# Rotary work between the projections, and all first modulation pieces requested at once

### What is the reference?

```python
def modulate(x, g, shift, scale):
    return rmsnorm(x, g) * (1.0 + scale) + shift
...
mp = jnp.split(silu_ctx @ mod_w[l] + mod_b[l], 6, axis=-1)
ms = jnp.split((silu_c @ mod_w[l] + mod_b[l])[:, None, :], 6, axis=-1)
hp = modulate(xp, norm1_g[l], mp[0], mp[1])
hs = modulate(xs, norm1_g[l], ms[0], ms[1])
...
a_q, a_k, a_v, b_qc, b_kvc, b_kr = jnp.split(h @ p['w_in'], ATTN_SPLITS, axis=-1)
a_q = rmsnorm(a_q.reshape(bsz, n, A_HEADS, 2, A_DQK), p['a_qk_g'][0])
a_k = rmsnorm(a_k.reshape(bsz, n, A_HEADS, 2, A_DQK), p['a_qk_g'][1])
b_q = (rmsnorm(b_qc, p['b_qa_g']) @ p['b_wq_up']).reshape(bsz, n, B_HEADS, B_DQK)
...
def axial_rope(x):
    ...
    x1, x2 = xf[..., :half], xf[..., half:]
    return jnp.concatenate([x1 * cos - x2 * sin, x1 * sin + x2 * cos], axis=-1).astype(x.dtype)
...
k_a = jnp.concatenate([ctx_a_k, axial_rope(a_k)], axis=1)
o_a = diff_attention(axial_rope(a_q), k_a, v_a, diff_lambda(p))
```

### Which lines change?

The six rotary jobs leave the end of the list: two run before the third group of projections (`ak`), one inside it, three after the first value job, where the last modulation pieces go too. Their order changes, GpSimd's cosine products and VectorE's sine products and sums go to matching places, and the sine product uses the buffer `bqc`. Of the first eight modulation pieces three stay in `raw`; the other five go to `modw` slots and are requested without a wait. The stream order of the late pieces shifts, and they are multiplied two places later between the projections. The vector table has a semaphore of its own, so the Silu no longer waits for the other tables, and the tokens are loaded second. The first weight `bqc01` is split in two chunks: ScalarE casts and VectorE subtracts the first, GpSimd does both for the second. The second weight is split after the norm on ScalarE. Two pieces of the attention stage are requested once `ak3` is done, the others after `va2`.

```diff
     names += numbered("N_aq", 4) + numbered("wq", 6) + numbered("kn", 4) + numbered("vb", 4)
-    names += numbered("N_bq", 4) + numbered("ak", 4) + numbered("N_bk", 4) + numbered("N_ak", 4) + numbered("va", 3)
-    names += numbered("rope", 6)
+    names += numbered("N_bq", 4) + ["rope0", "rope1", "ak0", "ak1", "rope2", "ak2", "ak3"]
+    names += numbered("N_bk", 4) + numbered("N_ak", 4) + ["va0", "rope3", "rope4", "rope5", "va1", "va2"]
     for u in range(len(UNITS) + 2):
         if u < len(UNITS):
...
     last = {}
-    stream = [("mod", (0, s, m)) for s in range(1) for m in range(MOD_PIECES)]
+    stream = [("mod", (0, 0, m)) for m in range(RAW)]
     early = [("split", "bqc01", "bqc1"), ("split", "bqc2kr", "bkr"), ("split", "kv01", "kv1"),
              ("split", "aq01", "aq1"), ("split", "aq23", "aq3"), ("plain", "wq012", "wq2"),
              ("plain", "wq345", "wq5"), ("plain", "wkv", "vb3"), ("split", "ak01", "ak1"),
              ("split", "ak23", "ak3"), ("split", "va_lo", "va2"), ("split", "va_hi", "va2")]
     for i, (kind, name, job) in enumerate(early):
         stream.append((kind, name))
-        if i < LATE_EARLY:
-            stream.append(("mod", (0, 1, i)))
+        if 0 <= i - 2 < LATE_EARLY:
+            stream.append(("mod", (0, 1, i - 2)))
         last[name] = JOB[job]
     stream += [("mod", (0, 1, i)) for i in range(LATE_EARLY, MOD_PIECES)]
     for i in range(4):
...
 def rope_targets(q_a, k_a, q_br, k_br):
     q, ke = slice(NPROMPT, NTOK), slice(2 * P, KEYS)
-    return [q_a[:, 0:2, q], q_a[:, 2:4, q], k_a[:, 0:2, ke], k_a[:, 2:4, ke], q_br[:, :, q], k_br[:, :, ke]]
+    return [q_a[:, 0:2, q], q_a[:, 2:4, q], q_br[:, :, q], k_br[:, :, ke], k_a[:, 0:2, ke], k_a[:, 2:4, ke]]
+ROPE_NORMS = (4, 4, 8, 12, 16, 16)
...
+            for pos in range(RAW):
                 load(pos)
-            finished(sp, JOB["va2"])
+            for i, name in enumerate(FIRST_MODS):
+                slot, use = WIDE_AT[name]
+                sp.dma_start(modw[:, slot, :], inp["wide_mods"][i]).then_inc(mod_in[slot], 16)
+            for pos in range(RAW, AT["wo0"]):
+                load(pos)
             for i, name in enumerate(CORE_MODS):
-                slot, use = CORE_AT[name]
-                if use > 1:
+                if i == 0:
+                    finished(sp, JOB["ak3"])
+                if i == 2:
+                    finished(sp, JOB["va2"])
+                slot, use = WIDE_AT[name]
+                if i >= MOD_SLOTS:
                     sp.wait_ge(mod_used, MOD_NO[BEFORE_IT[name]] + 1)
                 if i == len(CORE_MODS) - WO_KEPT:
                     for pos in range(AT["wo0"], AT["wo0"] + RAW):
                         load(pos)
-                sp.dma_start(modw[:, slot, :], inp["core_mods"][i]).then_inc(mod_in[slot], 16)
...
+            nlow = [1]
+            pos0 = AT["bqc01"]
+            pool.wait_ge(raw_in[pos0 % RAW], 16 * (pos0 // RAW + 1))
+            pool.wait_ge(mod_used, 5)
+            pool.tensor_copy(whi[:, 0, UNIT:], raw[:, pos0 % RAW, UNIT:]).then_inc(first_pool, 1)
+            pool.wait_ge(first_pool, 1)
+            pool.wait_ge(first_low, 1)
+            pool.wait_ge(hlo_ready, 2)
+            for i in range(2):
+                part = slice(UNIT + 512 * i, UNIT + 512 * (i + 1))
+                ins = pool.tensor_tensor(wlo[:, 0, part], raw[:, pos0 % RAW, part], whi[:, 0, part].bitcast(F32),
+                                         ALU.subtract)
+            ins.then_inc(lo_done, 1)
+            pool.wait_ge(hlo_ready, KC)
...
+            cosines(0)
+            cosines(1)
+            low_to("va_lo")
+            cosines(2)
             low_to("va_hi")
-            cos2 = ka("cos").unsqueeze(1).to_broadcast([P, 2, NLAT])
-            pool.wait_ge(katt_in, 16)
-            for i, tgt in enumerate(rope_targets(q_a, k_a, q_br, k_br)):
-                finished(pool, JOB[f"rope{i}"])
-                pool.tensor_tensor(tgt, tgt, cos2, ALU.mult).then_inc(cos_done, 1)
+            for i in range(3, 6):
+                cosines(i)
             pool.wait_ge(olo_ready, KC)
             pool.wait_ge(lo_done, SPLIT_NO["wo1"])
...
-            act.dma_start(vec[:, :], inp["vec"]).then_inc(tables_in, 16)
...
-            act.dma_start(x[:, :, :], inp["xT"]).then_inc(x_in, 16)
             act.dma_start(asq[:, 2, 0:256], inp["lam"]).then_inc(lam_in, 16)
-            act.wait_ge(tables_in, 48)
+            act.wait_ge(vec_in, 16)
             act.wait_ge(first_by_dve, 1)
...
-            act.wait_ge(first_by_dve, 3)
-            act.activation(lam[:, 2:4], lam[:, 0:2], ACT.Exp).then_inc(lam_exp, 1)
+            exp_and_log()
+            for kc in range(KC):
+                if kc >= SQS:
+                    act.wait_ge(sq_used, kc - SQS + 1)
+                if kc == SQS:
+                    act.wait_ge(first_by_dve, 3)
+                    act.activation(lam[:, 2:4], lam[:, 0:2], ACT.Exp).then_inc(lam_exp, 1)
...
+            pos0 = AT["bqc01"]
+            act.wait_ge(raw_in[pos0 % RAW], 16 * (pos0 // RAW + 1))
+            act.copy(whi[:, 0, 0:UNIT], raw[:, pos0 % RAW, 0:UNIT]).then_inc(hi_done, 1)
+            norm_hi(0)
             split_to("bqc2kr")
-            norm_hi(0)
             act.wait_ge(hlo_ready, KC)
             act.dma_start(katt[:, :], inp["katt"]).then_inc(katt_in, 16)
...
             def norm(phase):
+                if phase == 0:
+                    dve.wait_ge(hi_done, 1)
+                    dve.tensor_tensor(wlo[:, 0, 0:UNIT], raw[:, AT["bqc01"] % RAW, 0:UNIT],
+                                      whi[:, 0, 0:UNIT].bitcast(F32), ALU.subtract).then_inc(first_low, 1)
                 for kc in range(KC + AHEAD):
                     if kc < KC and phase:
                         scaled_x(kc)
...
                     (q_br[a:e, h // 2, :], q_br[a:e, h // 2, :], gq[a:e, 2:3], a, 0, NTOK)])
+            sin2 = ka("sin").unsqueeze(1).to_broadcast([P, 2, NLAT])
+            targets = rope_targets(q_a, k_a, q_br, k_br)
+            def rotary(i):
+                tgt = targets[i]
+                n = JOB[f"rope{i}"]
+                finished(dve, n)
+                tmp = bqc_flat[:, (i % 2) * 512:(i % 2 + 1) * 512].rearrange("p (a l) -> p a l", a=2)
+                took(dve.tensor_tensor(tmp, bk(n)[:, :].rearrange("p (a l) -> p a l", a=2), sin2, ALU.mult), n)
+                taken(dve, n)
+                dve.wait_ge(cos_done, i + 1)
+                dve.tensor_tensor(tgt, tgt, tmp, ALU.add).then_inc(roped, 1)
+            dve.wait_ge(katt_in, 16)
...
             for h in range(HEADS):
+                if h == 2:
+                    rotary(2)
                 taken(dve, JOB[f"ak{h}"])
                 i = len(releases)
...
                                           for ka_, kb_, ra, rb in ((0, 128, 0, 128), (256, 512, 128, 384))])
+            dve.wait_ge(rms_ready, 2 + len(RMS_ORDER))
+            for i in range(3, 6):
+                rotary(i)
...
                 wl = piece(wlo, name).rearrange("p (c k f) -> p c k f", k=kcs, f=P)
-                split_in(name)
+                if as_ready is hlo_ready:
+                    pe.wait_ge(first_low, 1)
+                else:
+                    split_in(name)
                 for c, job in enumerate(jobs):
+                    if as_ready is hlo_ready and c == 1:
+                        split_in(name)
                     dst = opened(job)[:, 0:NTOK]
                     for kc in range(kcs):
                         if as_ready is not None and c == 0:
...
                 ins.then_inc(jobs_done, 1)
-            pe.wait_ge(tables_in, 48)
             for m_ in range(MOD_PIECES):
                 mod_piece((0, 0, m_))
-                if m_ == 3:
+                if m_ == 1:
+                    pe.wait_ge(tables_in, 32)
                     norm_part(0, 0, KC)
             turn_mod(0, 0)
             late = [(0, 1, i) for i in range(MOD_PIECES)]
-            mod_piece(late[0])
-            mod_piece(late[1])
             pair("bqc01", [JOB["bqc0"], JOB["bqc1"]], hhi, hlo, as_ready=hlo_ready)
             pair("bqc2kr", [JOB["bqc2"], JOB["bkr"]], hhi, hlo)
+            mod_piece(late[0])
             pair("kv01", [JOB["kv0"], JOB["kv1"]], hhi, hlo)
+            mod_piece(late[1])
+            pair("aq01", [JOB["aq0"], JOB["aq1"]], hhi, hlo)
             mod_piece(late[2])
-            pair("aq01", [JOB["aq0"], JOB["aq1"]], hhi, hlo)
-            mod_piece(late[3])
             ones = k("ones")
             pe.wait_ge(asq_ready, 3)
             group("N_bqc", NTOK, [(ones, asq[:, i, 0:NTOK]) for i in range(3)])
             pair("aq23", [JOB["aq2"], JOB["aq3"]], hhi, hlo)
-            mod_piece(late[4])
+            mod_piece(late[3])
             pe.wait_ge(asq_ready, 6)
             group("N_kv", NTOK, [(ones, asq[:, i, 0:NTOK]) for i in (3, 4)])
...
                                          (ones[a:a + 64, :], asq[a:a + 64, (13 + h // 2) % 6, 0:NTOK])])
```

(128 more changed lines are left out.)

### What did one profiled run look like?

How to read it: one execution, slowest core, us unless ns; L and a number is a source line. 1 busy time by engine, 2 the same in 40 slices (tenths; PEclk the granted TensorE clock), 3 DMA queues, 4 the chain that set the end, 5 groups by cost and what they waited for, 6 DMA issues and landing times.

```text
span 1175.6 us, 16824 instructions
## 1 busy us (share of the span) xinstructions
PE 1057.0 (90%) x5726; PEld 826.1 (70%) x5726; DVE 669.7 (57%) x1122; ACT 644.4 (55%) x1152; POOL 317.0 (27%) x270
## 2 busy tenths in 40 slices
PE   4599997999989999999799999967767989999997
PEld 1486662445946788887499999956656985778885
DVE  0333545534255899996556550068765225699994
ACT  2523531436254778886556443389865324687880
POOL 0350613000402000000535655547755610100000
PEclk9699998999988999999899999989988999999999
DMA  8834518995038999995413323467650303999983
GB/s 331 318 112 165 192 50 316 400 412 184 1 141 323 400 411 411 411 404 212 170 36 121 134 108 129 149 183 206 153 132 35 144 1 120 376 411 409 411 324 125
DMA packets 86366, 266.71 MB, mean 227 GB/s; under 512 B 7328, under 2 KB 39584, under 8 KB 73248
## 3 DMA queue, kind: packets, MB, share of 16 engines
q1 hardware_dynamic: 78496, 243.30, 55.2%
q0 software_dynamic: 2880, 12.58, 2.8%
q10 hardware_dynamic: 4928, 10.01, 2.4%
HBM read 245.68 MB, written 15.47 MB: 222 GB/s over the span
## 4 chain that ended last, share of the span: by engine, by line
PE 69%; ACT 9%; DMA 7%; DVE 7%; POOL 4%; issue 3%; ACTq 0%; POOLq 0%; SPq 0%; DVEq 0%
PE bank L2021 16%; PE bank L2023 16%; PE bank L2022 16%; PE bank L2045 3%; POOL wlo L715 3%; PE bank L2291 3%; ACT seg L1277 2%; PE bank L2102 2%; ACT whi L836 2%; DMA rowb<-acs_rows 2%; DMA raw<-stream 2%; DMA h_blk<-h_rows,tok_of 2%; PE bank L2266 1%; PE bank L2145 1%; PE bank L2299 1%
## 5 line engine op out<-in xcount | busy, mean ns | idle before, releaser
L715 POOL TENSOR_TENSOR wlo<-raw,whi 128x512 fp32r<-128x512 f32 x160 | 209.4, 1339 | 295.7 <-ACT whi L836 289.9
L2021 PE MATMUL bank<-hhi,whi 128*128 128x384 f32 (+1 forms) x504 | 174.3, 346 | 9.1 <-DVE hlo L1392 5.4
L2022 PE MATMUL bank<-hlo,whi 128*128 128x384 f32 (+1 forms) x504 | 172.0, 341 | 0.0
L2023 PE MATMUL bank<-hhi,wlo 128*128 128x384 f32 (+1 forms) x504 | 171.8, 341 | 0.0
L1759 DVE TENSOR_TENSOR wlo<-raw_more,whi 128x1024 fp32r<-128x1024 f32 x108 | 129.2, 1221 | 16.6 <-ACT whi L1089 14.8
L1759 DVE TENSOR_TENSOR wlo<-raw,whi 128x1024 fp32r<-128x1024 f32 x108 | 128.1, 1219 | 9.2 <-ACT whi L1089 6.6
L1089 ACT CAST whi<-raw_more 128x1024 fp32r<-128x1024 f32 x108 | 111.4, 1049 | 31.4 <-PE bank L2023 26.7
L1089 ACT CAST whi<-raw 128x1024 fp32r<-128x1024 f32 x108 | 111.3, 1053 | 21.6 <-PE bank L2023 11.4
L2021 PE MATMUL bank<-whi,blk_hi 128*128 128x512 f32 x288 | 115.1, 400 | 0.0
L2022 PE MATMUL bank<-wlo,blk_hi 128*128 128x512 f32 x288 | 113.8, 395 | 0.0
L2023 PE MATMUL bank<-whi,blk_lo 128*128 128x512 f32 x288 | 113.8, 395 | 0.0
(11 more groups left out here) (348 smaller groups left out, 1969.7 us busy)
## 6 DMA issues: line engine op xcount, KB each, us to landing
raw<-stream SPq DMA_DIRECT2D x61, 1024.0 KB, 4.8
raw<-experts SPq DMA_DIRECT2D x108, 512.0 KB, 10.5
raw_more<-experts SPq DMA_DIRECT2D x108, 512.0 KB, 10.7
modw<-core_mods SPq DMA_DIRECT2D x32, 1024.0 KB, 7.6
rowb<-acs_rows SPq DMA_DIRECT2D x48, 256.0 KB, 5.3
shared<-shared SPq DMA_DIRECT2D x6, 1024.0 KB, 5.8
h_next<-h_blk SPq DMA_DIRECT2D x9, 512.0 KB, 9.2
y_rows<-y_sb ACTq DMA_DIRECT2D x9, 512.0 KB, 6.6
```

Of the source, the lines that this page charges most:

```text
L715: ins = pool.tensor_tensor(wlo[:, q % SPL, w], raw[:, pos % RAW, w], whi[:, q % SPL, w].bitcast(F32), ALU.subtract)
L2021: pe.matmul(dst, whi_, xhi_, start=first, stop=False)
L2022: pe.matmul(dst, whi_, xlo_, start=False, stop=False)
L2023: return pe.matmul(dst, wlo_, xhi_, start=False, stop=last)
```

### How long did it take before?

| What | Value |
|---|---|
| Median of 3 runs | 1180.57 us (1180.0 to 1180.94) |
| The profiled execution: time, span | 1177.37 us, 1175.6 us |
| TensorE, matmul: busy, share of the span | 1057.0 us, 90% |
| VectorE busy | 669.7 us, 57% |
| ScalarE busy | 644.4 us, 55% |
| GpSimd busy | 317.0 us, 27% |
| TensorE waits up to 260 us: for the Silu on ScalarE | 13.1 us, once |
| TensorE waits up to 260 us: for `raw` pieces | 12.9 us, 4 times, longest 7.2 us |
| TensorE waits up to 260 us: for the last rotary sum | 7.0 us, once |

### Faster or slower?

Change in run time: -1.0%.

The changed kernel took 1168.26 us (median of 4 runs, 1166.76 to 1169.68) against 1180.28 us before (4 runs, 1179.08 to 1180.94): 12.0 us less, ratio 0.9895 with a 95% interval of 0.9873 to 0.9917. The forecast was 1165.5 us, within 1157 to 1172 us.

The account below looks back on a forecast made before the run. It took the path over modulation and one normalisation at the start, and the 16.2 us between last value matmul and first score, as limits: 7.5 + 9 - 1.5 = 15 us saved, giving 1165.5 us, between 1157 and 1172 us.

Parts of the forecast that it names:

- The front: Modulation and first normalisation at the start: affine chain and last low part about 10 us earlier, 7.5 us kept.
- The 1 us that the forecast set aside: Projections at the start: splitting the second weights only after the normalisation may cost 1 us.
- The rotary part: Between last value matmul and first score, 16.2 us: rotary chain goes under the projections, saving about 9 us.
- six rotary matmuls (0.87 us for two): TensorE work between values and scores that stays but moves, with late pieces and a turn some 6 us.
- The attention stage: Its transfers, already at 411 GB/s and share 1.00, lose their head start; 1.5 us taken off the gain.
- The rival: Attention units and projections: TensorE waits for pieces and later splits, losing more than the gain, 1184 us; slower had chance 0.03.

Follow-up runs that it names:

- The first norm alone: The changed kernel with its rotary edits undone, rotary jobs and last late pieces back at the end; 1173.62 us, ratio 0.9943 to the kernel before.
- the rotary part alone: The kernel before with only the moved rotary jobs, last late pieces and first two attention requests of the change; 1177.12 us, ratio 0.9967.

### Why was the prediction right, and where its terms were off?

**What made the kernel faster.** Two gains that add up within their intervals, less one price: the first three projection groups are done 7.3 us sooner, the rotary chain no longer stands between the values and the scores (6.9 us), and the attention stage loses its head start (2.5 us). The first norm alone took the kernel to 1173.62 us (0.9943, 0.9921 to 0.9964), the rotary part alone to 1177.12 us (0.9967, 0.9940 to 0.9993); the product of the ratios is 0.9910, and both together gave 0.9895 (0.9873 to 0.9917), 12.0 us. In the traces the first score starts 13.75 us earlier and the last turn of the attention stage 11.2 us earlier.

**The front: forecast 7.5 us, 7.3 us measured.** The forecast said that the scale and shift of the first norm would start near 32.5 us and its last low part end near 42.7 us; they came at 33.18 and 43.4 us, against 42.65 and 52.9 us before. Of those 9.5 us the two late pieces, formerly in idle time, take 2.0 us of TensorE back. The 1 us that the forecast set aside for the later split of the second weight was not needed: there is no wait for its low part. In the traces the 9.5 us are an earlier start of the scale and shift and nothing else: from there to the last low part it takes 10.2 us before and after. The modulation row is copied 2.8 us earlier, and the scale starts 1.8 us behind that copy instead of 8.5 us; before, ScalarE cast both weights first, and stood 4.3 us waiting for the load of the second. Both halves of the edit carry the gain. With the pieces requested one by one and the sums of squares where they had been, the last low part came at 47.09 us and the first score 3.7 us later than in the changed kernel (185.6 against 181.9 us; 1171.35 us, ratio 0.9943). With the first weight split whole, as before, and the second cast ahead of the norm, the last low part came at 48.52 us and the first score 5.8 us later (187.7 us; 1173.99 us, ratio 0.9956). By the ratios the two runs lost 5.7 and 7.2 us, each uncertain by some 3.5 us (an estimate from the two intervals), so the traces' figures fit. At the last low part the losses are 3.7 and 5.1 us, but these are not shares of the 9.5 us: 2.6 of the 5.1 us is a slowdown that the kernel before did not have. What the earlier place of the sums does by itself, and the Silu's start at 6.1 us instead of 12.7 us, which is in both runs, was not tested.

**Why the split counts.** With the first weight split whole, the scale and shift start 2.55 us later, behind ScalarE's casts (0.3 us of that was there when the row was copied), and the parts are 2.6 us slower: from the start of the scale to the last low part it takes 12.8 us there and 10.2 us in the changed kernel. By the traces GpSimd sets that pace: while it subtracts without a break, a low part of 128x384 on VectorE takes 1.44 us and a cast 1.43 us, where they take 0.56 and 0.35 us without it. The change leaves it two subtractions in that stretch (2.82 us from 37.07 us) instead of eight, and beside those two a cast took 1.43 us as well. In the kernel before GpSimd was through with the first weight at 41.6 us, ahead of the scale, and had only the second beside the parts. Requesting all pieces at once brings both weights in together, and the split keeps the eight subtractions off the norm. The Trainium skill (SBUF — State Buffer, section "SBUF: two separate sides") says that the port pair that VectorE and GpSimd share is "an exclusive lock, not a bandwidth split", held for a whole instruction, and names a VectorE operation in a 2-port performance mode, or with two SBUF inputs against a GpSimd operation that reads SBUF. The traces agree with it: GpSimd's subtractions take 10.93 us for eight, 1.37 us each, and VectorE's steps become about that long, the low part with its two inputs and the cast with its one. In which mode the cast ran, no run shows.

**The rotary part: forecast 9 us, 6.9 us measured.** This term was mis-sized. The step that failed is "six rotary matmuls (0.87 us for two)": a chain row of 0.87 us with x2 was read as two matmuls, and is two records of one. After, six take 1.91 + 0.86 + 2.58 = 5.35 us instead of the 2.6 us counted. With the late pieces (2.71 us) and a turn (0.44 us) 8.5 us move with TensorE, and 0.8 us of waiting for the value copy stays: 16.2 - 8.5 - 0.8 = 6.9 us. The mechanism held: sine product, cosine product and sum run under the projections, and with the rotary part alone put into the kernel before, the stretch from the last small norm of the queries to the first score shrank by 6.9 us too (61.2 to 54.3 us).

**The attention stage: forecast 1.5 us given back, 2.5 us measured.** The stage from the first score to the last turn grew from 93.7 to 96.2 us, and TensorE waits 4.7 us for modulation pieces, five times, which it never did before. The missing head start is the cause: in the kernel before, with only one wait added so that all but two pieces are requested when the stage starts, it took 96.3 us, and as in the changed kernel the growth lies ahead of the stage's first finished modulation row; with the rotary work left at the end and the first norm changed, the stage took 93.6 us. The stores that now fall into the stage are not needed to explain it. With the rotary part alone it took 97.3 us; the 1.1 us more than in the changed kernel go with the granted clock, which fell to 0.66 from 258 to 262 us there (two rows of TensorE took 1.3 us longer) and not in the changed kernel.

**What was left out.** About 0.5 us: the `wkv` weights are requested, in order, behind a late piece whose slot frees only when the third `wq` job ends, and TensorE waits 0.7 us for them.

**The sum.** 7.3 - 0.5 + 6.9 - 2.5 = 11.2 us by stages, 12.0 us by the timed medians, 15 us forecast: inside the range, 2.8 us above the predicted time. By stages the forecast was 3.8 us too high: 2.1 us for the rotary part, 1.0 us for the attention stage, 0.5 us for the `wkv` weights, 0.2 us for the front. The 0.8 us by which the medians exceed the stages were not located. The rival, that waits in the attention units and projections eat the whole gain (1184 us), named the right place for a loss, and far too much of it: 3 us were lost there.

### What carries over to other kernels?

When work is taken from ahead of a stage that streams, the stream loses its head start by the same time: read how full the transfers already run before booking the gain, and test it by delaying the requests alone. While others wait for small steps on VectorE, long work on GpSimd is not free: put it before or behind them; the split by chunk leaves two of eight subtractions beside them. A small table that is needed early goes ahead of a large load in its queue. Count how many records of a trace row belong to one instruction of the source before a row's time is divided.

### What did the runs show of the hardware that was not expected?

A table of 96 KB (`modb`), which ScalarE requested at 2.13 us behind the tokens (1.5 MB), landed after 15.7 us; in the kernel before, which requested the tokens behind the table, it took 11.1 us. Three rows of DMA issues (size, us from issue to landing), of the kernel before, the changed kernel, and the changed kernel with its five pieces requested one by one:

```profile
modb<-modb ACTq DMA_DIRECT2D x1, 96.0 KB, 11.1
```

```profile
modb<-modb ACTq DMA_DIRECT2D x1, 96.0 KB, 15.7
```

```profile
modb<-modb ACTq DMA_DIRECT2D x1, 96.0 KB, 15.7
```

So it is not the eight pieces in flight that delay the table: with three it is as late. All traces with the tokens ahead of it have 15.7 to 16.3 us, all with the tokens behind it 10.0 to 11.1 us. TensorE waited 3.4 us for the table, and the products of six pieces stood behind the sums. Loading the tokens second thus has a price of its own, which no run took apart.

In the kernel before, the granted clock of TensorE was at its lower level (0.50, 1.2 GHz) from 32 to 52 us, after a wait of 3 us and with TensorE busy 6.7 of the 16 us up to 48 us. After, it fell at about 37 us, behind a wait of 3.5 us between the last modulation turn and the first projection. When it rose again differed between the changed kernel and the one with its rotary part put back, whose instructions up to there are the same: the late piece behind the second projection group came at 57.75 and 58.99 us, a difference as large as some of the edits make.
